# Expert input weights laid over the partitions by rows of 128 instead of by runs of four rows

**Trace summary.** The page is one execution under the profiler, slowest core; times in us unless marked ns, Lnnn a source line. Parts: engine busy times, 40 slices in busy tenths (PEclk is TensorE's granted clock), DMA queues, the critical chain, the costliest instruction groups (busy, mean ns, idle before and its releaser), DMA issues.

```text
span 1812.3 us, 30818 instructions
## 1 busy us (share of the span) xinstructions
PE 1402.1 (77%) x13389; PEld 1058.6 (58%) x13389; DVE 579.2 (32%) x797; ACT 452.9 (25%) x642; POOL 120.4 (7%) x32
## 2 busy tenths in 40 slices
PE   3999999889876666667665999979887766666765
PEld 3989999879634333334334999978743423433432
DVE  5658756643101001001004586565410100101002
ACT  4444544444101001001003545444210100100101
POOL 3501101024100000000003010010000000000000
PEclk7999999998988888989876999999897988987986
DMA  9463357343699999999997424662279999999993
GB/s 336 167 207 117 115 211 249 123 157 123 237 421 420 421 422 421 421 421 421 420 418 266 163 94 154 242 232 93 94 282 421 421 421 420 420 420 422 419 420 136
DMA packets 116900, 534.18 MB, mean 295 GB/s; under 512 B 9346, under 2 KB 12698, under 8 KB 98844
## 3 DMA queue, kind: packets, MB, share of 16 engines
q1 hardware_dynamic: 108552, 519.14, 72.2%
q10 hardware_dynamic: 8212, 13.00, 2.0%
HBM read 525.83 MB, written 6.29 MB: 294 GB/s over the span
## 4 chain that ended last, share of the span: by engine, by line
PE 38%; DMA 38%; DVE 10%; issue 8%; ACT 4%; POOL 1%; ACTq 0%; POOLq 0%; SPq 0%; DVEq 0%
DMA ring<-in_w_expert_out 31%; PE banks L1250 17%; PE banks L1556 5%; PE banks L1277 5%; DMA ring<-in_w_expert_in 4%; PE banks L1528 3%; PE banks L1513 3%; DMA ring<-in_w_in 2%; PE banks L1567 1%; DVE m_lo L817 1%; ACT w_hi L485 1%; DVE hT L804 1%; DVE w_lo L772 1%; DVE arena L1125 1%; POOL w_lo L455 1%
## 5 line engine op out<-in xcount | busy, mean ns | idle before, releaser
L1513 PE MATMUL banks<-ring,arena 128*32 128x256 f32 x4160 | 299.0, 438 | 147.1 <-DMA ring<-in_w_expert_in 141.8
L1513 PEld LDWEIGHTS banks<-ring,arena 128*32 128x32 f32 x4160 | 138.1, 122 | 290.2 <-DMA ring<-in_w_expert_in 182.9
L1250 PE MATMUL banks<-h_hi,w_hi 128*128 128x256 f32 x848 | 242.2, 286 | 3.4 <-DVEq L762 3.4
L1250 PE MATMUL banks<-h_hi,w_lo 128*128 128x256 f32 x848 | 239.9, 283 | 0.0
L772 DVE TENSOR_TENSOR w_lo<-ring,w_hi 128x2048 fp32r<-128x2048 f32 (+1 forms) x87 | 178.1, 2047 | 144.4 <-ACTq L472 135.1
L1556 PE MATMUL banks<-ring,arena 128*32 128x256 f32 x2080 | 164.2, 469 | 75.2 <-DMA ring<-in_w_expert_out 68.2
L485 ACT CAST w_hi<-ring 128x2048 fp32r<-128x2048 f32 (+1 forms) x114 | 196.9, 1727 | 86.3 <-PE banks L1250 35.8
L1123 DVE TENSOR_TENSOR arena<-arena,banks 128x128 f32<-128x128 f32 x65 | 18.8, 289 | 592.5 <-ACT arena L727 592.0
L1250 PE MATMUL banks<-h_lo,w_hi 128*128 128x256 f32 x720 | 203.6, 283 | 0.0
L727 ACT ACTIVATE arena<-banks 128x128 f32<-128x128 f32 x65 | 18.1, 278 | 718.8 <-PE banks L1513 718.8
L455 POOL TENSOR_TENSOR w_lo<-ring,w_hi 128x2048 fp32r<-128x2048 f32 (+1 forms) x27 | 119.9, 4452 | 1073.0 <-ACTq L472 1073.0
(11 more groups left out here) (279 smaller groups left out, 1991.0 us busy)
## 6 DMA issues: line engine op xcount, KB each, us to landing
ring<-in_w_expert_in SPq DMA_DIRECT2D x130, 2048.0 KB, 23.9
ring<-in_w_expert_out SPq DMA_DIRECT2D x65, 2048.0 KB, 25.2
ring<-in_w_in SPq DMA_DIRECT2D x24, 2048.0 KB, 8.2
ring<-in_w_xkv SPq DMA_DIRECT2D x8, 2048.0 KB, 12.4
ring<-in_w_branch SPq DMA_DIRECT2D x12, 1024.0 KB, 5.1
ring<-in_w_out SPq DMA_DIRECT2D x4, 2048.0 KB, 8.2
ring<-in_w_xq SPq DMA_DIRECT2D x4, 2048.0 KB, 8.0
ring<-in_w_xo SPq DMA_DIRECT2D x4, 2048.0 KB, 8.0
```

Of the source, the lines that this page charges most:

```text
L1250: ins = pe.matmul(acc, stationary(a, k), moving(b, k), start=k == 0 and n == 0, stop=k == kc - 1 and n == 2)
L1513: ins = pe.matmul(G[32 * j:32 * j + 32, :], xTe[:, k, e * SL:(e + 1) * SL], w[:, k % 4, :, j * P:(j + 1) * P], start=k == 0, stop=k == KC - 1,
```

**Old kernel.**

| | before |
|---|---|
| time, median of 3 runs | 1814.19 us (1812.73 to 1814.79) |
| the profiled execution: own time, span | 1814.19 us, 1812.3 us |
| TensorE busy, weight loads | 77%, 58% |
| VectorE, ScalarE, GpSimd busy | 32%, 25%, 7% |
| SyncE's load queue, share of 16 DMA engines | 72.2% |
| chain that ended last | PE 38%, DMA 38%, DVE 10%, issue 8% |
| of it, waits for `w_expert_out`, `w_expert_in` | 31%, 4% |
| loads of `w_expert_in`, `w_expert_out` | 130, 65 of 2048 KB |
| issue to landing, median | 23.9 us, 25.2 us |
| packets | 116,900, of them 98,844 under 8 KB |

**Task.**

```python
def hierarchical_moe(h, w_rg, b_rg, w_re, b_re, w_e1, w_e2):
    ...
    def expert_block(args):
        xb, e = args
        gu = xb @ w_e1[e]                       # w_e1[e]: 1024 x 1024
        return (jax.nn.silu(gu[:, :EXPERT_FF]) * gu[:, EXPERT_FF:]) @ w_e2[e]   # 512 x 1024

    ys = lax.map(expert_block, (xs, blk_e)).reshape(n_slot, dm)
    y = jnp.zeros((n_tok + 1, dm), xt.dtype).at[slot_t].add(ys * slot_w[:, None])[:n_tok]
    return y.reshape(bsz, seq, dm)
```

**Modification.** The input halves of an expert are read from memory with row `h*512 + k*128 + p` in partition `p`, place `k`, instead of row `h*512 + 4*p + k`. The copy to `htok` no longer permutes. The bytes of a load, the slots, the order of loads and the matmuls are the same.

```diff
-                w1 = A["w_expert_in"][layer].rearrange("e (h p k) n -> e h p (k n)", h=2, p=P)
+                w1 = A["w_expert_in"][layer].rearrange("e (h k p) n -> e h p k n", h=2, p=P)
                 w2 = A["w_expert_out"][layer].rearrange("e (k p) n -> e p k n", p=P)
 
                 def expert_unit(slot, e, x, loaded):
 
                     src = w1[bass.ds(e, 1), x] if x < 2 else w2[bass.ds(e, 1)]
-                    sp.dma_start(ring[:, slot, :] if x < 2 else ring[:, slot, :].rearrange("p (k n) -> p k n", k=4),
-                                 src.squeeze(0)).then_inc(loaded, 16)
+                    sp.dma_start(ring[:, slot, :].rearrange("p (k n) -> p k n", k=4), src.squeeze(0)).then_inc(loaded, 16)
...
                 for i in range(4):
-                    evac(layer, "htok", i, htok[:, i // 2, (i % 2) * 512:(i % 2) * 512 + 512].rearrange("t (k p) -> t k p", k=4),
-                         "htok_ready", view=lambda a: a.rearrange("t (p k) -> t k p", k=4))
+                    evac(layer, "htok", i, htok[:, i // 2, (i % 2) * 512:(i % 2) * 512 + 512], "htok_ready", view=lambda a: a)
```

**After the run.** Slower: a run takes 1.4% more time than it did.

The kernel after the change takes 1841.03 us (median of 4 runs, 1836.68 to 1844.78), before 1814.49 us: ratio 1.0139, 95% interval 1.0125 to 1.0153, 26.5 us slower. The profiled execution has a span of 1840.1 us against 1812.3.

What follows compares the result with a forecast made beforehand. The prediction took the load queue to bound the two expert stages, some 885 us of the span. It added 13 us for smaller packets to 1814.2 us, giving 1827 us, with a range of 1806 to 1848 us.

Steps and rivals of the forecast that it cites:

- The bound: In the two expert stages, some 885 us of the span, the load queue is the bound at 421 GB/s.
- its one term: Expert stages: 4 KB packets slow 130 loads; 39 us at face value, 13 to 20 us taken, 13 us summed.
- The copy to htok: Plain copy of transposed tokens replaces eight strided ones of 586 ns; even at 100 ns less each, under 1 us gained.
- The way to a faster result: Expert stages: shorter packets finish loads more evenly, 426 instead of 421 GB/s, 10 us off, 1804 us; chance of faster 0.18.

**Why the direction was right and the size wrong.**

**The bound.** The prediction held that the load queue sets the pace in the two passes over the experts, some 885 us of the span, and that the change acts there alone. That was right. The DMA engines' share in the first pass was 1.01 to 1.04 in every kernel tried, the stage's rate went from 421 to 408 or 409 GB/s, and 885 us x (421/408.5 − 1) = 27 us is the measured loss of 26.5 us (1814.5 to 1841.0). In the span, 14.7 us were lost up to the end of the second layer's dense part, nearly all in the first pass, and 13 in the second.

**The main cause.** The change cuts each of 130 loads of 2 MB into 512 packets of 4 KB instead of 128 of 16 KB, 49,920 packets more for the same bytes, and each costs the engines a fixed time: 26.5 us x 16 engines / 49,920 = 8.5 ns. Runs with other packet sizes follow this line. With the input matrix in 8 KB packets the kernel was 8.3 us slower than before (1822.35 us), with it in 2 KB packets, a load then being a half of the columns and the products wrong ones, 58.4 us slower (1873.35 us), and with the output matrix too in 16 KB packets, without the permutation that this would need, 14.8 us faster (1799.23 us): 8.0, 8.0 and 9.5 ns a packet. These three changed the order in which memory is read as well. Kernels whose ring slots lie 16,512 bytes apart clear it, in that layout: from 16 KB packets (1799.62 us) to 4 KB packets in the same memory order, with the rows 32 bytes apart in SBUF (1825.94 us), 26.3 us were lost, 8.4 ns a packet, and with the new memory order and the new copy on top nothing more (1825.58 us).

The packet records of the traces show the fixed part directly. In the load queue from 560 to 940 us a packet of 2 KB took 88.7 ns on average (2 KB kernel), one of 4 KB 163.9 (kernel after), one of 8 KB 314.7 (8 KB kernel) and one of 16 KB 616.5 (kernel before). All four lie on one line, 37.7 ns for each KB and 13 ns for the packet. Less than the 13 ns arrives in the time; the share above 1 says that the records of an engine overlap, and more so with small packets.

The Trainium skill says in "DMA: Bandwidth & Descriptors", section "Why small descriptors are slow (HBM only)", that a packet has a fixed cost of about 3 cycles and that a descriptor brings 32 bytes of metadata; with the 850 MHz and 32 bytes a cycle that the Trainium skill gives on the same page under "Where 436 GB/s comes from", that is an estimate of 4.7 ns. The runs agree that there is a fixed cost, and it counts from 2 to 16 KB; their 8.5 ns is larger, and the 4.4 ns that were left with slots 16,512 bytes apart are close to it.

**The size.** The prediction took the right sign and the wrong size of its one term. It compared 1.5 us windows of one kernel, 411 GB/s for small packets and 437 for large ones, and read 39 us out of them. It distrusted that, because the windows scatter and the stage's mean of 421 lies below what the pair gives, took a third to a half, 13 to 20 us, and put the lower end, 13 us, into the sum. This is the step that failed: the term measured 26.5 us. The means of whole stages show what the windows stood for. With all expert loads in 4 KB packets the rate is 409 GB/s, with all in 16 KB packets 427. A load of 2.10 MB takes 5.13 instead of 4.91 us, and 130 of them make 28 us. So the pair of windows had overstated the gap (26 against 18 GB/s). The small-packet mean was good to 2 GB/s and the large-packet one was 10 too high, which the stage's mean had hinted at; but no row gave the size of the discount, and with it the term came out at half of what was measured. There was a tighter reading at hand: 411 GB/s, the windows that look like the kernel after, against the stage's own 421 gives 885 x 10/411 = 21.5 us.

**The copy to htok.** Held to be worth under 1 us either way; the copies took 587 ns instead of 586. Right. With rows spaced by 32 bytes, the old memory order with the old copy took 1825.94 us and the new ones 1825.58.

**The way to a faster result** (shorter packets let the engines finish more evenly, 426 GB/s) didn't happen: the rate fell to 408 or 409.

**What the prediction didn't see.** After the change SyncE's queue is held 4.7 us by the median issue of an expert load, where it had been 0.33 to 0.38, and the chain that ended last puts 11% of the span on it. Keeping at most three loads under way brought the issues back to 0.37 us and left the time at 1841.33 us and the rate at 409 GB/s. The wait goes with many packets under way and isn't what makes the loads slow.

**What stays open.** Half of the 8.5 ns depends on the places in SBUF. With its slots 16,512 bytes apart instead of 16,384 the kernel before took 1799.6 us and the kernel after 1813.2, so that the change then cost 13.6 us, 4.4 ns a packet. With the ring moved from byte 16,512 to 16,640, and all that lies behind it by as much, the kernel after took 1814.6. The packet records show it too: from 560 to 940 us a 4 KB packet took 163.9 ns in the kernel after, 159.5 with the padded slots and 159.4 with the moved ring. The Trainium skill states in "DMA: Bandwidth & Descriptors", section "How a descriptor splits into AXI transactions", that reads start at multiples of 256 bytes and that a start off such a multiple costs the beats of the bytes ahead of it. If writes did the same, 128 bytes a packet would be an estimate of 4.7 ns, or 29 us for the 99,840 packets: the moved ring agrees (26.5 us gained), but the padded slots don't, since half of them still start 128 past a multiple of 256 and the whole gain came all the same (27.8 us). With the rows 32 bytes apart, where a quarter of the expert packets start at such a multiple, 15 us came. Which property of the place matters isn't settled, nor whether it is the ring's. The kernel before with the moved ring wasn't tried, and in the ring without padding no run changed the memory order alone.

**What to carry to other kernels.**

Where a stage lives on its load rate, count its packets: as many bytes as possible that lie together on both sides, in one packet, and price a packet by a fixed time from the stage's own rates (here 4 to 9.5 ns on one of 16 engines). If a trace holds the new kind of packet beside the old, take its rate at face value against the stage's mean, and don't halve a difference only because it scatters. A blocked queue in the chain of waits is worth one run before it is believed.

**What was not expected of the hardware.**

- 128 bytes of unused space ahead of the ring were worth 26.5 us to the changed kernel (1841.0 to 1814.6 us), as much as the change had cost.
- A ring with slots of 16,512 bytes instead of 16,384 was worth 14.2 us to the kernel before (1813.9 to 1799.6 us) and 27.8 us to the kernel after: 4.6 and 4.5 ns a packet. Rows spaced by 32 bytes gave 12 us of it back.
- Issues of SyncE's queue went from 0.38 to 4.7 us (medians) with all expert loads in 4 KB packets. That cost nothing: with issues of 0.37 us the kernel took 1841.33 us instead of 1841.03.
- The time of a packet in the trace was a straight line in its size from 2 to 16 KB, 88.7, 163.9, 314.7 and 616.5 ns, with 13 ns left at size nothing.
